# Three products per block pair in a compression layer, and later waits for stores

**Trace summary.** How to read it: one execution, slowest core, us unless ns; L and a number is a source line. 1 busy time by engine, 2 the same in 40 slices (tenths; PEclk the granted TensorE clock), 3 DMA queues, 4 the chain that set the end, 5 groups by cost and what they waited for, 6 DMA issues and landing times. The chain is left out here.

```text
span 2015.5 us, 33734 instructions
## 1 busy us (share of the span) xinstructions
PE 1852.3 (92%) x12585; PEld 1640.5 (81%) x12585; DVE 1041.5 (52%) x1828; ACT 769.6 (38%) x1543; POOL 711.4 (35%) x724
## 2 busy tenths in 40 slices
PE   6999989969989999689999899799999999999997
PEld 4787767858767887477778687799999999999996
DVE  5635543456434554567777744543444335443446
ACT  4301111202535445557777733423222332223322
POOL 0111111222114322434556722545433453444540
PEclk9999989989989999789999999899999999999998
DMA  6031101357699973430000032121021211122023
GB/s 182 23 125 43 43 13 65 91 174 111 109 119 124 118 121 53 89 84 12 11 12 22 6 126 80 43 63 57 28 64 43 64 43 43 43 64 63 25 93 127
DMA packets 157156, 141.97 MB, mean 70 GB/s; under 512 B 16761, under 2 KB 138314, under 8 KB 156674
## 3 DMA queue, kind: packets, MB, share of 16 engines
q1 hardware_dynamic: 149746, 128.28, 26.8%
q0 software_dynamic: 4096, 8.40, 2.8%
q10 hardware_dynamic: 3152, 3.15, 0.5%
HBM read 124.27 MB, written 19.69 MB: 71 GB/s over the span
## 5 line engine op out<-in xcount | busy, mean ns | idle before, releaser
L2183 PE MATMUL banks<-halves 128*128 128x258 f32 (+2 forms) x5760 | 703.6, 284 | 17.3 <-DVE core L2432 9.8
L2183 PEld LDWEIGHTS banks<-halves 128*128 128x128 f32 x5760 | 698.0, 190 | 21.6 <-issue 15.0
L468 POOL TENSOR_TENSOR halves<-core,halves 128x512 fp32r<-128x512 f32 (+3 forms) x239 | 355.8, 1499 | 458.1 <-ACT halves L464 458.1
L459 PE MATMUL banks<-hidden 128*128 128x512 f32 (+1 forms) x1344 | 310.7, 387 | 10.6 <-DVE hidden L468 10.6
L464 ACT ACTIVATE halves<-core 128x512 fp32r<-128x512 f32 (+2 forms) x253 | 173.1, 700 | 385.3 <-PE banks L2183 333.3
L459 PEld LDWEIGHTS banks<-hidden 128*128 128x128 f32 x1344 | 241.5, 192 | 56.9 <-issue 11.4
L1221 PE MATMUL banks<-arena,ahead 128*128 128x254 f32 (+2 forms) x864 | 184.1, 369 | 2.3 <-ACT arena L1360 2.3
L1221 PEld LDWEIGHTS banks<-arena,ahead 128*128 128x128 f32 x864 | 154.3, 190 | 28.5 <-issue 9.4
L1808 POOL TENSOR_SCALAR arena<-arena,kept 128x64 f32<-128x64 f32 (+8 forms) x192 | 123.8, 657 | 130.0 <-DVE arena L1860 127.9
L2444 DVE TENSOR_TENSOR core<-banks,core 128x516 f32<-128x516 f32 x144 | 99.2, 693 | 80.9 <-PE banks L2183 80.9
L1135 POOL DMA_DIRECT2D arena<-in_cache_kv x128 | 68.2, 533 | 195.3 <-PE banks L1263 175.8
(11 more groups left out here) (241 smaller groups left out, 2309.9 us busy)
## 6 DMA issues: line engine op xcount, KB each, us to landing
core<-in_cache_kv SPq DMA_DIRECT2D x120, 128.0 KB, 5.5
core<-in_w_gate SPq DMA_DIRECT2D x22, 512.0 KB, 4.0
core<-in_w_up SPq DMA_DIRECT2D x22, 512.0 KB, 5.3
core<-in_w_down SPq DMA_DIRECT2D x22, 512.0 KB, 4.1
core<-in_x_prompt SPq DMA_DIRECT2D x16, 512.0 KB, 3.3
arena<-in_cache_kv SPq DMA_DIRECT2D x128, 64.0 KB, 5.5
arena<-in_cache_kv POOLq DMA_DIRECT2D x128, 64.0 KB, 5.9
retention<-in_w_in SPq DMA_DIRECT2D x16, 448.0 KB, 6.1
```

Source lines behind the costliest of these rows:

```text
L459: done = pe.matmul(out, left[a], right[b], start=(first and i == 0), stop=(last and i == 2))
L468: return engine.tensor_tensor(lo, x, hi.bitcast(F32), ALU.subtract)
L2183: done = pe.matmul(out, w[a], x[b], start=(first and n == 0), stop=(last and n == 2), skip_group_check=True)
```

**Old kernel.**

| | before |
|---|---|
| median of 3 runs (lowest to highest) | 2016.84 us (2013.91 to 2017.36) |
| profiled execution: time, span | 2017.17 us, 2015.5 us |
| busy over the span: TensorE, VectorE, ScalarE, GpSimd | 1852.3, 1041.5, 769.6, 711.4 us |
| 592 to 634 us (one step): TensorE, VectorE, ScalarE, GpSimd busy | 41.06, 23.09, 20.75, 13.07 us |
| 634 to 676 us (the next): the same | 41.06, 23.10, 20.75, 13.07 us |
| granted TensorE clock in both | 1.00 of full speed |
| share of time the DMA engines were busy, 634 to 676 us | 0.95 |

**Task.**

```python
def compress(rows, pos_emb, w1, w2):
    L = rows.shape[0]
    nb = (L - CMP_BLK) // CMP_STRIDE + 1
    idx = np.arange(nb)[:, None] * CMP_STRIDE + np.arange(CMP_BLK)[None, :]
    blk = rows[idx] + pos_emb[None, :, None, :]
    blk = blk.transpose(0, 2, 1, 3).reshape(nb, KV_GROUPS, CMP_BLK * HEAD_DIM)
    return jax.nn.gelu(blk @ w1) @ w2
```

**Modification.** For sequences 4 to 8 (`paired` steps) the chunks are taken in pairs. With A and B the two halves of the weights and x the chunks, block 2j is x[2j] A + x[2j+1] B and block 2j+1 is x[2j+1] A + x[2j+2] B. Both share the middle product x[2j+1] (A + B): block 2j is (x[2j] - x[2j+1]) A plus the middle, and block 2j+1 is (x[2j+2] - x[2j+1]) B plus the middle. So three products of 64 pairs (two groups, 128 columns) stand where two of 127 blocks (254 columns) stood. ScalarE copies the odd chunks only, VectorE forms two differences for each quarter, ScalarE copies the middle product from PSUM, and VectorE adds it to the two others ahead of the Gelu. VectorE forms the summed weights once, at step 2. The importance product stands after the first quarter of the value layer, before: after the second. The second layer (`compressed`) follows the key layer's first quarter. Two of the four gatings of the retention output move from steps 4 and 5 to steps 6 and 7. The waits for the gate rows and the turned queries move from the end of the projection to the loads of the next stage.

```diff
@@ stage_project, end
-                sp.wait_ge(s["rows_out"], 32)
-                sp.wait_ge(s["turned_out"], 16 * TP)
@@ stage_sequences, sync
+            sp.dma_start(m.cst, io.const[:, N_LATE:]).then_inc(s["const_in"], 16)
+            sp.wait_ge(s["turned_out"], 16 * TP)
             sp.dma_start(S0, io.state_in).then_inc(s["r_state_in"], 16)
-            sp.dma_start(m.cst, io.const[:, N_LATE:]).then_inc(s["const_in"], 16)
+            sp.wait_ge(s["rows_out"], 32)
             sp.dma_start(m.R4[0:NR, :, :], io.ret_rows.rearrange("b h j e -> (b h) j e")).then_inc(s["r_rows_in"], 16)
@@ free_turn_bank
             wait(eng, "b_kept", i - 1)
+            wait(eng, "b_diffs", diffs_before(i - 1))
@@ tensor
+            def paired_products(kv, i):
+
+                for h in range(2):
+                    first, second = (m.w1v[:, 2 * b + h, i, :] if kv else
+                                     (m.w1k_first, m.w1k_rest)[i // 2][:, 2 * b + h, i % 2, :] for b in range(2))
+                    for at, x, w, n in ((0, m.even, first, HD), (P, m.odd, m.wsum[kv][:, h, i, :], HD),
+                                        (2 * P, m.next, second, HD - 1)):
+                        for mt in range(2):
+                            out = m.banks[:, 2 + mt, at:at + P].rearrange("p (g n) -> p g n", g=2)[:, :, 0:n]
+                            last = pe.matmul(out, w[:, P * mt:P * mt + P], x[:, h, i, :, 0:n],
+                                             start=(i == 0 and h == 0 and at == 0),
+                                             stop=(i == 3 and h == 1), skip_group_check=True)
+                return last
@@ compress
-                if kv == 0 and step > 1:
+                if kv == 0 and step > 1 and not paired(step):
                     compressed(step - 1)
...
-                wait(pe, "b_gelu", 2 * done)
+                if paired(step - 1 + kv):
+                    pe.wait_ge(s["b_summed"], pairs_before(done))
+                else:
+                    wait(pe, "b_gelu", 2 * done)
+                if paired(step):
+                    pe.wait_ge(s["b_wsum"], kv + 1)
...
+                    if paired(step):
+                        pe.wait_ge(s["b_diffs"], diffs_before(TURN_AT["kv"[kv], step, i] + 1))
+                        last = paired_products(kv, i)
+                    for k in () if paired(step) else (i, 4 + i, 8 + i, 12 + i):
...
+                    if i == 0 and kv == 0 and paired(step):
+                        compressed(step - 1)
...
-                    if i == 1 and kv == 1 and 1 <= step - 1:
+                    if i == (0 if paired(step) else 1) and kv == 1 and 1 <= step - 1:
                         importance(step - 1)
@@ scalar
+                    if paired(step):
+                        act.activation(m.odd[:, :, i, :, :],
+                                       m.banks[:, u % 2, :].rearrange("p (g n w h) -> p w h g n", g=2, w=2, h=2)[:, 1],
+                                       ACT.Copy).then_inc(s["b_kept"], 1)
+                        continue
...
+            def keep_middle(step, kv):
...
+                act.wait_ge(s["b_hidden"], done + 1)
+                act.wait_ge(s["r_gated"], 2)
+                wait(act, "b_summed", pairs_before(done))
+                act.activation(m.middle, m.banks[:, 2:4, P:2 * P], ACT.Copy).then_inc(s["b_middle"], 1)
...
+                    keep_middle(step, 1)
+                    if paired(step):
+                        keep_turned(step + 1, 0, range(1))
                     gelu(step, 1)
...
-                        keep_turned(step + 1, 0)
+                        keep_turned(step + 1, 0, range(1 if paired(step) else 0, 4))
@@ vector
+            def keep_diffs(step, kv, i):
...
+                dve.tensor_tensor(m.even[:, :, i, :, :], x, odd, ALU.subtract)
+                dve.tensor_tensor(m.next[:, :, i, :, 0:HD - 1], x[:, :, :, 1:HD], odd[:, :, :, 0:HD - 1], ALU.subtract
+                                  ).then_inc(s["b_diffs"], 1)
+
+            def sum_pairs(step, kv):
...
+                dve.tensor_tensor(out[:, :, :, :, 0], x[:, :, 0], mid, ALU.add)
+                dve.tensor_tensor(out[:, :, :, 0:HD - 1, 1], x[:, :, 2, :, 0:HD - 1], mid[:, :, :, 0:HD - 1], ALU.add
+                                  ).then_inc(s["b_summed"], 1)
...
                     dve.tensor_scalar(SR[:, SEL], SR[:, SEL], bst[:, 8:9], None, ALU.mult).then_inc(s["b_scaled"], 1)
+                    sum_pairs(step, 0)
...
+                    keep_diffs(step, 1, 0)
+                    keep_diffs(step, 1, 1)
                     dve.wait_ge(s["sc_kept"], 6 * (q - 1) + 1)
...
                     dve.tensor_tensor(cg, other, mine, ALU.is_gt)
+                    keep_diffs(step, 1, 2)
                     own.after(dve.tensor_tensor(ce, other, mine, ALU.is_equal))
+                    keep_diffs(step, 1, 3)
                     own.after(dve.tensor_tensor(ce, ce, m.tie[0:8], ALU.mult))
                     own.after(dve.tensor_tensor(cg, cg, ce, ALU.add))
                     own.after(dve.tensor_reduce(imp, cg, AX.X, ALU.add))
+                    sum_pairs(step, 1)
+                    keep_diffs(step + 1, 0, 0)
+                    keep_diffs(step + 1, 0, 1)
                     own.after(dve.tensor_scalar(m.blkm[0:8, 1:1 + NRANK], imp, TOP - 0.5, NEG, ALU.is_gt, ALU.mult))
...
                     own.after(added)
+                    keep_diffs(step + 1, 0, 2)
                     dve.tensor_reduce(bst[:, 5:6], SR[:, SEL], AX.X, ALU.max, negate=True).then_inc(s["b_sel_max"], 1)
-                    if q <= 4:
+                    keep_diffs(step + 1, 0, 3)
+                    if q == 1:
+                        sum_weights()
+                    if q <= 2:
                         gate_retention(q - 1)
+                    elif q in (5, 6):
+                        gate_retention(q - 3)
```

More of the change, by code:

```diff
@@ L283, in place_mixer @@
     b = Room(m.rest, 0)
-    m.XT = b(16 * XCOLS).rearrange("p (j g c) -> p j g c", j=8, g=2)
+    m.XTflat = b(16 * XCOLS)
+    m.XT = m.XTflat.rearrange("p (j g c) -> p j g c", j=8, g=2)
     place_constants(m, b(NCONST - N_LATE), N_LATE)
@@ L298, in place_mixer @@
     m.SR = b(2688)
+    m.even, m.odd = (m.XTflat[:, SEQ * i:SEQ * i + SEQ].rearrange("p (h i g n) -> p h i g n", h=2, i=4, g=2)
+                     for i in range(2))
+    m.next = m.mixT[:, 0, 0:SEQ].rearrange("p (h i g n) -> p h i g n", h=2, i=4, g=2)
+    m.wsum = [m.S0[:, 2048 * i:2048 * i + 2048].rearrange("p (a k n) -> p a k n", a=2, k=4) for i in range(2)]
     m.w2 = [b(128).rearrange("p (m n) -> p m n", m=2) for _ in range(2)]
@@ L308, in place_mixer @@
     m.osm = b(128)
+    m.pairsum = m.mixT[:, 1, 0:512].rearrange("p (m n) -> p m n", m=2)
+    m.middle = m.mixT[:, 1, 512:768].rearrange("p (m n) -> p m n", m=2)
     m.cg, m.ce = (b(NRANK * NRANK).rearrange("p (j i) -> p j i", j=NRANK) for _ in range(2))
@@ L474 @@
                 "att_masked", "kd_done", "o_done", "state_done", "state_out", "gates_kept", "gates_late", "gate_done",
-                "turned_out", "keys_out", "rows_out", "sample_sum") + tuple(f"slot_out{k}" for k in range(5))
+                "keys_out", "sample_sum") + tuple(f"slot_out{k}" for k in range(5))
 def first_half(io, x):
@@ L966, in chunks_of, with paired, diffs_before, pairs_before @@
     return (SEQ if seq_of(step) == 0 else PAST) // CH
+def paired(step):
+    return 4 <= step <= NB_SEQ
+def diffs_before(count):
+    return sum(u[0] != "s" and paired(u[1]) for u in TURNS[:count])
+def pairs_before(done):
+    return sum(paired(d // 2 + 1) for d in range(done))
 def turn_uses():
@@ L1217, in compress @@
                     pe.wait_ge(s["b_kept"], TURN_AT["kv"[kv], step, i] + 1)
-                    for k in (i, 4 + i, 8 + i, 12 + i):
+                    if paired(step):
+                        pe.wait_ge(s["b_diffs"], diffs_before(TURN_AT["kv"[kv], step, i] + 1))
+                        last = paired_products(kv, i)
+                    for k in () if paired(step) else (i, 4 + i, 8 + i, 12 + i):
                         w = m.w1v[:, k // 4, i, :] if kv else (m.w1k_first, m.w1k_rest)[i // 2][:, k // 4, i % 2, :]
@@ L1372, in keep_keys @@
                 act.activation(dst, m.banks[:, u % 2, :], ACT.Copy).then_inc(s["b_kept"], 1)
+            def keep_middle(step, kv):
+                if not paired(step):
+                    return
+                done = 2 * (step - 1) + kv
+                act.wait_ge(s["b_hidden"], done + 1)
+                act.wait_ge(s["r_gated"], 2)
+                wait(act, "b_summed", pairs_before(done))
+                act.activation(m.middle, m.banks[:, 2:4, P:2 * P], ACT.Copy).then_inc(s["b_middle"], 1)
             def gelu(step, kv):
                 nb, cols = chunks_of(step) - 1, block_cols(step)
+                if paired(step):
+                    act.wait_ge(s["b_summed"], pairs_before(2 * (step - 1) + kv + 1))
                 act.wait_ge(s["b_hidden"], 2 * (step - 1) + kv + 1)
```

(33 more changed lines are left out.)

**Outcome.** Run time went up by 0.76%.

The changed kernel takes 2031.57 us (median of 4 runs, 2031.23 to 2033.44), and the kernel before took 2016.55 us beside it: a ratio of 1.0076, 95% interval 1.0062 to 1.0091. It is 15 us slower. The forecast was 2013.5 us, with a range of 2004 to 2020.

What follows compares the result with a forecast made beforehand. TensorE was taken to hold the kernel before, busy 41.06 of each 42.00 us step. 2016.8 - 2.7 (late stores) - 2.5 (fourth key layer) + 2 (later steps) = 2013.6; predicted 2013.5 us, range 2004 to 2020.

Steps and rivals of the forecast that it cites:

- That a record of the new products costs 0.11 us, so that TensorE saves up to 34 us: First layers, paired steps: 96 records of at most 128 columns at 0.11 us each; 34 us less TensorE work in five steps.
- 14 less 10.4 us: TensorE time per first layer: about 14 us for 64 records before, 10.4 us for the three products' 96 records.
- That little of this would show, as the step hangs on the chain through ScalarE and VectorE: Paired steps: little of the saved TensorE work expected in the time, since the step then hangs on other engines.
- That each step could therefore be taken at its full-clock length: Each later step taken at 42.1 us, with 0 to 1 us added: 2 us in all.
- That the probabilities would be ready 5 us into the value layer, for a wait of 2.4 us: Value layer: importance product comes 2.6 us in, its probabilities 5 us in; about 2.4 us idle.
- That the third and fourth quarters of the value layer would wait for differences: Value layer: these quarters wait for differences that VectorE forms between ranking operations of 1.1 us, one stretched to 2.77 us.
- That the layer would end after 15 to 16 us: Value layer of the paired steps: ends 15 to 16 us after its start, as before.
- That the later waits for stores are worth 2.7 us: Start of the stage: other engines start 7 us earlier, SyncE's page loads only 2.7 us, so 2.7 us remain.
- That the key layer of step 4 would gain 2 to 3 us: Fourth key layer, after the wait for pages and with no ranking before it: some 2 to 3 us gained.
- The way to slower that the forecast named: Two turned banks: each difference adds its latency, 2 us more per step, ending at 2021 us; slower had chance 0.19.

**Why the prediction was wrong.**

The forecast was 2013.5 us and the kernel took 2031.57, outside the range, 15 us slower than before. The main cause is TensorE's clock. Between the weighted values of step 4 and those of step 9, five of the steps that each serve one sequence, the pairs take 27.2 us of work at full clock from TensorE. The other engines' chain does not get shorter, and so the work turns into pauses. Behind pauses the granted clock fell to 0.50 of full speed, and that added some 16.1 us (busy time times the missing share of the clock, in windows of 1 us). With the pauses filled by 27 idle products a step the clock stayed at 1.00 and the kernel took 2014.75 us, 16 us less, level with the kernel before (ratio 0.9998). Only the waits for stores moved, without the pairs, gave a ratio of 0.9986; so the pairs cost 18 us, and filling took 16 of them back.

**That a record of the new products costs 0.11 us, so that TensorE saves up to 34 us** was right at full clock: 0.61 us for four in a row, of which those behind the first add 0.11 each. At half clock four took 1.06 us. Full-clock work fell by 27.2 us in the stretch named, which has nine of the ten changed layers; at 3.4 us a layer it would be 30.6. (The forecast's own terms, 14 less 10.4 us, give 3.6 us a layer, not 3.4.)

**That little of this would show, as the step hangs on the chain through ScalarE and VectorE** was right at full clock, for four of the five steps. With the pauses filled they took 42.4 to 42.9 us, inside the 42.1 to 43.1 us forecast for each, where they took 42.1 before. The fifth took 41.1 us instead of 38.2, 2.9 us more, where 0 to 1 was forecast.

**That each step could therefore be taken at its full-clock length** was the step that failed. The forecast counted about 2.4 us idle at the importance product (the small product on which VectorE's ranking of the blocks depends), further waits for differences, and products that end early and wait for the probabilities, and then priced everything behind them at 0.11 us a record. The five steps took 46.1, 44.5, 46.8, 42.3 and 46.4 us; the only one with a clock of 1.00 was the 42.3 us one. The kernel before had 8.2 us of pauses in this stretch and did no work at a lowered clock; the changed one had 38.7 us. TensorE was busy 198.39 of 206.58 us there before and 187.28 of 226.02 us after, and the forecast had no term for the clock. The Trainium skill, TensorE: Matmul & The Clock Gate, section "What's actually happening", says that a hardware monitor "sets K/N based on how busy the PE has been recently", where PE is TensorE and K/N the share of clock pulses that pass, with levels of 1.2 and 2.4 GHz. The traces here agree in the levels, 0.50 and 1.00 and nothing between them except in windows that span a change, and in that half clock came only behind pauses in this stretch.

**That the probabilities would be ready 5 us into the value layer, for a wait of 2.4 us** was mis-sized. In three of the five layers the wait was 3.7 to 4.1 us, in the fifth 2.8; in one it was 1.97 us. In the layer of step 5 the probabilities were ready after 7.1 us, and TensorE waited 4.09 us. The operation started when forecast, but took 2.40 us instead of 0.27, since GpSimd's copy of the next sequence's keys ran from 653.38 to 655.28 us; VectorE's operation ended 0.09 us later. The kernel before had this collision too, but one operation further on, where nothing waited: the copy was recorded 5.27 us after the layer's start there and 5.11 us here, a shift of 0.16 us. With the copy held until the probabilities were written, the operation took 0.27 us in every layer, the wait was 1.96 us and the kernel took 2017.40 us, 13 us less by the ratios. In the traces 8.0 us of this gain was idle time and 4.2 us half clock. The Trainium skill, SBUF — State Buffer, section "Who interferes with whom", says that GpSimd and VectorE's two-port operations share a port pair, which whoever issues first holds for the whole instruction, so that the other fully blocks. The trace agrees in the end times, 0.09 us apart. It does not show who was first, as the copy is recorded 0.41 us behind the operation that it held up, and no run shows whether the operation was a two-port one.

**That the third and fourth quarters of the value layer would wait for differences** held in one layer of five only, with 1.11 us. **That the layer would end after 15 to 16 us** missed by 2 us: in step 5 it took 18.0 us, where a layer took 15.3 before. With the pauses filled, so at full clock and with the collision left in, it was 16.4 us; 1.6 us of the 18.0 are thus the clock's.

**That the later waits for stores are worth 2.7 us** agrees with the run: that part alone took 2012.92 us against 2014.86, 2.8 us by the ratio, with an interval from 0.2 to 5.4 us. TensorE started 7.6 us earlier, and behind the pages of step 4, for which it waited 10.59 instead of 8.97 us, 2.7 us were left. **That the key layer of step 4 would gain 2 to 3 us** was nearly so: from its first transposes to the values it took 19.9 us instead of 21.9.

**The way to slower that the forecast named**, 2 us a step from the latency that differences add to the two turned banks, was near in size: TensorE's waits that a difference ended were 0.56 us at the transposes and 1.19 us at the next key layer's first products, in nearly every step. But it does not explain the loss. A kernel without the differences and sums was slower still, 2039.42 us, with pauses of the same total (38.3 us), as a wait of 2.25 us for the Gelu stood there instead, and with 25.6 us added by half clock. Nor was it the place of the importance product: one quarter later, the kernel took 2035.23 us, because a wait of 3.77 us for the third quarter's differences took its place.

With both, the pauses filled and the copy held, the kernel took 2007.54 us, a ratio of 0.9952, 7 us less than the moved waits alone give. So the pairs would have gained with the clock up and the copy out of the way.

What stays open is why, with equal waits, the clock fell in some steps and not in others: in the kernel with the later copy two steps kept it (40.8 and 41.0 us) and two lost it (45.5 and 44.0 us). Open too is the collision's full price at full clock: it is 2.1 us in each of two steps, but in two others the 1.4 us between the filled kernels can also come from idle products that outlasted the wait.

**What to carry to other kernels.**

Before removing work from a TensorE that is busy all the time, ask what chain sets the step when it is gone. If that chain is as long as the step, the work becomes pauses, and the price of what follows has to be read from rows at half clock too. A quick test is to fill the pauses with idle products: what the time then loses was the clock's, and what is left belongs to the waits. The filling must be no longer than the wait: here 16 products took 3.82 us, and where the wait was only 2 us they held the next product back by 1.6 us. And look at what an operation's neighbours on other engines do a few tenths of a microsecond later, when a shift puts it on the path.

**What the runs showed of the hardware.**

The clock fell behind short pauses. **The changed kernel with GpSimd's copy held until the probabilities were written, windows around the weighted values of one step:**

```profile
616.00:629.00 13.00, 12.96 (x118) 12.48 (x117) 8.11 (x17) 6.12 (x14) 0.00 (x0) 1.00 0.75 106
629.00:631.00 2.00, 0.53 (x9) 0.54 (x9) 1.97 (x4) 1.67 (x2) 0.00 (x0) 1.00 1.16 123
631.00:637.00 6.00, 6.00 (x67) 4.64 (x65) 0.40 (x2) 2.10 (x4) 0.00 (x0) 0.51 1.15 123
```

TensorE had worked for 12.96 of 13 us. A single pause of 1.50 us followed, and behind it came six microseconds at half clock, in which it was never idle. Before the runs I had thought only of long pauses as dear, such as the 9 us wait for the pages of step 4. Products of the identity with itself, whose results nobody reads, were enough to keep the clock at 1.00 when 27 a step stood in the pauses. And removing work from another engine's path can make a kernel slower than leaving it: without VectorE's differences and sums two steps took 51 us, against 42 to 47 us with them; half clock added 7.6 and 7.9 us in them.

An operation of VectorE that takes 0.27 us took 2.40 us beside a 1.90 us copy on GpSimd, and 0.27 us again once the copy was held back.
